# Mixture-of-experts layers: norm, first expert, gather and mixing rearranged around their stage borders

**Profiler page.** How to read it: one execution, slowest core, us unless ns; L and a number is a source line. 1 busy time by engine, 2 the same in 40 slices (tenths; PEclk the granted TensorE clock), 3 DMA queues, 4 the chain that set the end, 5 groups by cost and what they waited for, 6 DMA issues and landing times. The chain is left out here.

```text
span 2385.3 us, 36214 instructions
## 1 busy us (share of the span) xinstructions
PE 2142.3 (90%) x12334; PEld 1754.9 (74%) x12334; DVE 1684.5 (71%) x2810; ACT 1376.9 (58%) x2157; POOL 278.5 (12%) x357
## 2 busy tenths in 40 slices
PE   4999899989997999978889699998599998799995
PEld 3899876679996666657667477787487886677774
DVE  4885545568746488987764589997638774699995
ACT  2664414456546245666552578876457863588883
POOL 0000000000000056456400001110100000011100
PEclk8999999999999999998999799999799997899997
DMA  6455341265542766620012399999322221699992
GB/s 221 160 185 176 120 150 54 84 234 192 171 155 80 261 233 230 235 92 1 2 64 87 137 350 391 386 389 354 112 92 72 79 89 53 250 397 394 394 397 104
DMA packets 127302, 454.97 MB, mean 191 GB/s; under 512 B 13872, under 2 KB 17840, under 8 KB 127024
## 3 DMA queue, kind: packets, MB, share of 16 engines
q1 hardware_dynamic: 116208, 413.14, 47.1%
q0 software_dynamic: 10944, 39.85, 4.4%
HBM read 431.97 MB, written 20.97 MB: 190 GB/s over the span
## 5 line engine op out<-in xcount | busy, mean ns | idle before, releaser
L2755 DVE TENSOR_TENSOR moe_w_lo<-ring,moe_w_hi 128x1024 fp32r<-128x1024 f32 x384 | 462.5, 1221 | 60.3 <-ACT moe_w_hi L2693 55.3
L2693 ACT CAST moe_w_hi<-ring 128x1024 fp32r<-128x1024 f32 x384 | 399.0, 1049 | 129.6 <-PE ps L236 119.9
L373 DVE TENSOR_TENSOR ffn_w_lo<-ring,ffn_w_hi 128x1024 fp32r<-128x1024 f32 x132 | 161.0, 1222 | 101.3 <-ACT ffn_w_hi L325 101.1
L234 PE MATMUL ps<-moe_w_hi,moe_own 128*128 128x512 f32 x512 | 214.0, 418 | 12.1 <-DVE moe_own L2762 11.1
L235 PE MATMUL ps<-moe_w_lo,moe_own 128*128 128x512 f32 x512 | 205.1, 401 | 0.0
L236 PE MATMUL ps<-moe_w_hi,moe_own 128*128 128x512 f32 x512 | 205.1, 401 | 0.0
L325 ACT CAST ffn_w_hi<-ring 128x1024 fp32r<-128x1024 f32 x132 | 137.4, 1044 | 107.5 <-PE ps L236 107.5
L234 PE MATMUL ps<-ffn_h_hi,ffn_w_hi 128*128 128x256 f32 x608 | 173.3, 285 | 11.1 <-DVE ffn_w_lo L373 11.1
L235 PE MATMUL ps<-ffn_h_lo,ffn_w_hi 128*128 128x256 f32 x608 | 172.0, 283 | 0.0
L236 PE MATMUL ps<-ffn_h_hi,ffn_w_lo 128*128 128x256 f32 x608 | 172.0, 283 | 0.0
L234 PE MATMUL ps<-ffn_hid,ffn_w_hi 128*128 128x256 f32 x448 | 130.7, 292 | 13.6 <-DVE ffn_w_lo L373 9.7
(11 more groups left out here) (560 smaller groups left out, 5641.6 us busy)
## 6 DMA issues: line engine op xcount, KB each, us to landing
ring<-in_weights SPq DMA_DIRECT2D x766, 512.0 KB, 5.4
expert_rows<-moe_y POOLq DMA_DIRECT2D x32, 512.0 KB, 7.2
token_rows<-moe_token_rows SPq DMA_DIRECT2D x6, 512.0 KB, 3.3
sq<-in_cmp_w SPq DMA_DIRECT2D x1, 2048.0 KB, 8.2
both<-in_x SPq DMA_DIRECT2D x1, 1024.0 KB, 6.1
both<-in_context SPq DMA_DIRECT2D x1, 1024.0 KB, 8.3
out<-both SPq DMA_DIRECT2D x4, 256.0 KB, 2.2
cols<-in_cols SPq DMA_DIRECT2D x1, 720.5 KB, 9.0
```

The lines of the kernel that those rows point to most:

```text
L234: pe.matmul(out, w_hi, x_hi, start=start, stop=False)
L373: dve.tensor_tensor(w_lo[:, u % WB], k.ring[:, (first + u) % RING], w_hi[:, u % WB], ALU.subtract).then_inc(w_split, 1)
L2693: act.copy(w_hi[:, j % WB].rearrange("p h f -> p (h f)"), k.slot(act, first + GU + j, e).rearrange("p a f -> p (a f)")).then_inc(w_rounded, 1)
L2755: dve.tensor_tensor(w_lo[:, j % WB].rearrange("p h f -> p (h f)"), k.ring[:, (first + GU + j) % RING].rearrange("p a f -> p (a f)"), w_hi[ ...
```

**Starting point.**

| what | value |
|---|---|
| time, median of 3 runs | 2383.14 us (2382.57 to 2384.45) |
| profiled execution | 2387.04 us, span 2385.3 us |
| mean granted TensorE clock | 0.949 |
| TensorE busy | 2142.3 us (90%) |
| VectorE busy | 1684.5 us (71%) |
| ScalarE busy | 1376.9 us (58%) |

**Computes.**

```python
def rmsnorm_2(x, g):
    y = x * rsqrt(mean(x * x, axis=-1, keepdims=True) + EPS)
    return y * g
...
# N_EXPERTS = 16, TOP_K = 2, D_EXPERT = 512, D_MODEL = 1024
# h = rmsnorm_2(x, g) * (1 + scale) + shift
# out = sum over a token's two experts of share * (silu(h @ w_gate) * (h @ w_up)) @ w_down
# x = x + gate * out
```

**Patch.** It has six parts. (1) The squares, sums, root and reciprocal of the route's norm move into the end of the mixer before it, while that mixer's output tiles still come. (2) The wait for the stored token rows moves from the end of the route to the first gather. (3) The first expert's token parts get a buffer of their own (`own_first`), so that the second expert's rows are turned and split during the first expert's up product and not behind it. (4) The rows of a token's lower-numbered expert are gathered during the last expert, ahead of the last expert's store on the same queue; the combine gathers the other rows alone and mixes in another order of operands. (5) In the combine all parts are mixed and turned before the sums. (6) In the odd mixer, the first three weight splits are laid between the norm's tiles.

```diff
 def moe_route
-                sp.wait_ge(rows_stored, 16 * tt_n)
-                norm_tensor(k, pe, norm, n)
-                norm_scalar(k, act, norm, xin, n)
-                mod_norm_vector(k, dve, norm, x, segs, gain, n, made)
+                mod_norm_vector(k, dve, x, segs, gain, made)
...
 def even_out
+                def x_sum(m):
+                    pe.wait_ge(x_squared, m + 1)
+                    mm = pe.matmul(k.ps[:, NORM_BANK, :], k.ones[:, :], k.sq[:, m, :], start=(m == 0), stop=(m == KD - 1))
...
+                    if n >= KD + 2:
+                        x_sum(n - KD - 2)
+                for m in range(KD - 2, KD):
+                    x_sum(m)
...
+                def x_square(m):
+                    act.wait_ge(freed, KD + m + 1)
+                    act.activation(k.sq[:, m, :], x[:, m, :], ACT.Square).then_inc(x_squared, 1)
...
+                act.wait_ge(x_summed, 1)
+                act.activation(k.root[:, :], k.ps[:, NORM_BANK, :], ACT.Sqrt, scale=1.0 / D, bias=k.eps[:, 0:1]).then_inc(x_rooted, 1)
...
+                dve.wait_ge(x_rooted, 1)
+                dve.reciprocal(k.rstd[:, :], k.root[:, :])
...
 def moe_experts
+                pool.wait_ge(rows_stored, 16 * tt_n)
                 for e in range(2):
                     fetch(e)
                 for e in range(-1, EXPERTS):
+                    if e == EXPERTS - 1:
+                        pool.wait_ge(rows_picked, 1)
+                        pool.wait_ge(y_stored, 16 * (EXPERTS - 1))
+                        for tt in range(tt_n):
+                            pool.indirect_dma_start(out=lower[:, tt, :], out_offset=None, in_=y_hbm[0:(EXPERTS - 1) * P, :],
+                                                    in_offset=bass.IndirectOffsetOnAxis(ap=pick[:, 1, tt:tt + 1], axis=0)
+                                                    ).then_inc(got_lower[tt], 16)
...
+                        of = own if down else own_first
                         for t in range(GU):
-                            slot(e, at + t, (own[:, 0, t, :], own[:, 1, t, :]), UP, t == 0, t == GU - 1)
+                            slot(e, at + t, (of[:, 0, t, :], of[:, 1, t, :]), UP, t == 0, t == GU - 1)
+                            if not down and t < 2:
+                                turn_in(s, i + 1, t)
...
-                    else:
-                        for half in range(2):
-                            turn_in(s, i + 1, half)
...
-                        split(e, 8, 9, 10, 11, 12, 13, 14)
+                        split(e, 8, 9, 10)
+                        round_own(e + 2, 0)
+                        split(e, 11)
+                        round_own(e + 2, 1)
+                        split(e, 12, 13, 14)
                         gate(e, GU + KE)
                         split(e, 15)
-                        for half in range(2):
-                            round_own(e + 2, half)
...
 def moe_combine
                 for tt in range(tt_n):
-                    for c, to in enumerate((rows, other)):
-                        pool.indirect_dma_start(out=to[:, tt, :], out_offset=None, in_=y_hbm,
-                                                in_offset=bass.IndirectOffsetOnAxis(ap=pick[:, c, tt:tt + 1], axis=0)
-                                                ).then_inc(got[tt], 16)
+                    pool.indirect_dma_start(out=rows[:, tt, :], out_offset=None, in_=y_hbm,
+                                            in_offset=bass.IndirectOffsetOnAxis(ap=pick[:, 0, tt:tt + 1], axis=0)
+                                            ).then_inc(got[tt], 16)
...
-                for tt in range(PER):
-                    turn(tt)
-                if len(segs) > 1:
-                    turn(PER)
-                    sums(0, range(KD // 2))
-                    turn(PER + 1)
-                    sums(0, range(KD // 2, KD))
-                sums(len(segs) - 1, range(KD))
+                for tt in range(tt_n):
+                    turn(tt)
+                for j in range(len(segs)):
+                    sums(j)
...
                 def mix(tt):
                     dve.wait_ge(scaled, tt + 1)
-                    dve.scalar_tensor_tensor(rows[:, tt, :], other[:, tt, :], share[:, 1, tt:tt + 1], rows[:, tt, :],
+                    dve.wait_ge(got[tt], 16)
+                    dve.scalar_tensor_tensor(rows[:, tt, :], rows[:, tt, :], share[:, 0, tt:tt + 1], lower[:, tt, :],
...
 def odd_mixer
+                    for m in range(KD):
+                        pe.wait_ge(x_squared, m + 1)
+                        mm = pe.matmul(k.ps[:, 0, 0:T], k.ones[:, :], k.sq[:, m, 0:T], start=(m == 0), stop=(m == KD - 1))
+                    mm.then_inc(x_summed, 1)
...
-                    first_splits()
-                    mod_norm_high(k, act, shift, made, h_hi, rounded, by_column=True)
+                    split(0)
+                    mod_norm_high(k, act, shift, made, h_hi, rounded, by_column=True,
+                                  behind=lambda t: split(t) if 0 < t < WB else None)
...
-                    for n in range(O0 + WB, NS):
-                        split(n)
+                    for m in range(KD):
+                        split(O0 + WB + m)
+                        act.wait_ge(x_made, m + 1)
+                        act.activation(k.sq[:, m, 0:T], x[:, m, T:T2], ACT.Square).then_inc(x_squared, 1)
+                    act.wait_ge(x_summed, 1)
+                    act.activation(k.root[:, 0:T], k.ps[:, 0, 0:T], ACT.Sqrt, scale=1.0 / D, bias=k.eps[:, 0:1]).then_inc(x_rooted, 1)
...
+                    dve.wait_ge(x_rooted, 1)
+                    dve.reciprocal(k.rstd[:, 0:T], k.root[:, 0:T])
```

More of the change, by code:

```diff
@@ L1458, in mod_keep, with mod_norm_vector @@
     return last
[L1461 to L1465, removed]
+def mod_norm_vector(k, dve, x, segs, gain, made):
     for t in range(KD):
@@ L1494, in token_order, with mod_norm_high @@
     return of.rearrange("p (r w) -> p r w", r=ROWS) if by_column and j else of
-def mod_norm_high(k, act, shift, made, h_hi, rounded, by_column=False):
+def mod_norm_high(k, act, shift, made, h_hi, rounded, by_column=False, behind=None):
     for t in range(KD):
@@ L1502, in mod_norm_high, with mod_norm_split @@
                            bias=shift[:, t, j:j + 1]).then_inc(rounded, 1)
-def mod_norm_split(k, dve, x, gain, shift, made, rounded, h_hi, h_lo, h_split, by_column=False):
+        if behind:
+            behind(t)
+def mod_norm_split(k, dve, x, gain, shift, made, rounded, h_hi, h_lo, h_split, by_column=False, behind=None):
     for t in range(KD + 1):
@@ L1511, in mod_norm_split @@
                                          ALU.mult, ALU.mult).then_inc(made, 1)
+            if t == 0 and behind:
+                behind(0)
         if t:
@@ L1517, in mod_norm_split @@
             last.then_inc(h_split, 1)
+            if t < KD and behind:
+                behind(t)
 def cf_order():
@@ L2309, in _ @@
                         next_splits(4 + t // 4)
+                def x_square(m):
+                    act.wait_ge(freed, KD + m + 1)
+                    act.activation(k.sq[:, m, :], x[:, m, :], ACT.Square).then_inc(x_squared, 1)
+                act.activation(k.root[:, 0:1], k.eps[:, 0:1], ACT.Sqrt)
                 for n in range(6, NS):
                     next_splits(n)
+                    if n > KD:
+                        x_square(n - KD - 1)
+                x_square(KD - 1)
+                act.wait_ge(x_summed, 1)
+                act.activation(k.root[:, :], k.ps[:, NORM_BANK, :], ACT.Sqrt, scale=1.0 / D, bias=k.eps[:, 0:1]).then_inc(x_rooted, 1)
             @block.vector
@@ L2383, in moe @@
     rows_hbm, y_hbm = hbm
+    rows_stored = k.ctx.enter_context(nc.semaphore(f"{name}_rows_stored"))
+    got_lower = [k.ctx.enter_context(nc.semaphore(f"{name}_got_lower{t}")) for t in range(tt_n)]
+    lower = k.sq[:, :, :].rearrange("p a b -> p (a b)").rearrange("p (t d) -> p t d", d=D)
     with ExitStack() as local:
@@ L2419, in moe_route @@
         top = sb("top", [P, 4, tt_n])
-        with stage_semaphores(nc, f"{name}_route", *NORM_SEMS, "made", "ready", "routed", "scored", "score_turned", "picked",
-                              "placed", "counted", "turned", "kept", "rows_stored") as sems, nc.Block(name=f"{name}_route", no_gpsimd_drain=True) as block:
-            norm, (made, ready, routed, scored, score_turned, picked, placed, counted, turned, kept, rows_stored) = sems[:4], sems[4:]
+        with stage_semaphores(nc, f"{name}_route", "made", "ready", "routed", "scored", "score_turned", "picked",
+                              "placed", "counted", "turned", "kept") as sems, nc.Block(name=f"{name}_route", no_gpsimd_drain=True) as block:
+            made, ready, routed, scored, score_turned, picked, placed, counted, turned, kept = sems
             UNITS, BANKS = 2 * tt_n, 4
@@ L2535, in _, with moe_experts @@
                 tt_(late[:, :, :], late[:, :, :], comb[:, :, :], ALU.mult)
```

(46 more changed lines are left out.)

41 lines of the change are left out of this document (19 added, 22 removed).

**Predicted.** Dependent chains across stage borders, where TensorE waits, were taken to bound the kernel. Terms of 4 + 0.5 + 1.6 + 5 + 2.7 + 3 + 4, about 21 us, gave 2362 us, with 2353 to 2370 holding it 8 times in 10.

**Effect.** Faster: a run takes 0.76% less time than it did.

| what | before | after |
|---|---|---|
| time, median | 2382.86 us (2379.72 to 2384.45) | 2366.53 us (2363.3 to 2368.01) |
| ratio after/before, 95% interval | | 0.9924 [0.9908, 0.994] |
| profiled execution | 2387.04 us | 2367.23 us |
| mean granted TensorE clock | 0.949 | 0.951 |

What follows compares the result with a forecast made beforehand.

Steps and rivals of the forecast that it cites:

- First route's norm: Before the first mixture: 14.4 us from last x update to first scaled tile becomes about 7; sums cost 3; net 4 us.
- Second route's norm: In the odd mixer: the same norm move gives about 2.5 us, chained weight splits take some 2 back; 0.5 us.
- The rows' wait: Before the experts: without the wait for stored rows the 2.73 us gap falls to 1.1 us; 1.6 us.
- First expert's parts: Second expert's start: transposes inside the loop save about 2 us per mixture; with some half-clock start perhaps spared, together 5 us.
- The hoped-for spared clock: At the second expert's start: a shorter pause may spare some half-clock start, counted within the 5 us for both mixtures.
- Odd mixer's start: Odd mixer's first product: two of three weight splits leave the chain ahead of it; 2.7 us.
- Last combine: At the end: one gather less (1.29 us), no scaling (1.15 us) and half the later queue give 3 us.
- First combine: First, four-part combine: some 5 us, less 1 to 2 us if early gathers delay the last store; 4 us.
- The strongest way to a slower kernel: Sums and chained splits stall mixers' output products about 15 us, early gathers delay the last store; about 2390 us; slower 0.02.

**Why the prediction was mostly right, and where its terms failed.**

**The outcome.** The kernel became faster by 16.3 us (2382.86 to 2366.53) because chains of dependent work at the stages' borders became shorter while TensorE's work stayed nearly the same (busy 2142.3 before, 2135.6 after). The main part lies at the start of the two mixtures of experts: norm, wait for the stored rows and first expert's parts together took 11.9 us less of the 19.8 us between the profiled executions (5.2 + 1.5 + 4.3 + 0.8). Some of this belongs to the executions: these stretches took 191.0 to 192.9 us in the four kernels that have all three parts and 200.6 and 202.9 in the two that have none, so 7.7 to 11.9 us are shown. The last combine gave 4.0, the first 2.1, the odd mixer 0.5. The second mixture's other experts took 1.4 less, which no part explains. With the combine's two parts alone (early gathers and new order of mixing, put on the kernel before) the kernel took 0.9973 [0.9956, 0.999] of the time before, with everything 0.9924 [0.9908, 0.994]: by these ratios and by the stretches the larger part is outside the combines.

The forecast of 2362 us rested on a sum of 21 us. The reading that a border's wait counts nearly in full held; several terms were of the wrong size, and their errors partly cancelled. The sizes shown below add up to some 13 to 15 us and not to 21, so that the forecast came near the measured 16.3 is in part luck.

- **First route's norm, 4 us forecast: 0.4 to 0.9 shown.** The way from the last update of x to the first scaled tile fell as forecast, to 6.8 us; with the norm alone put back it was 12.8. The failed step is the price of the sums in the mixer's gapless products: six at two passes near 0.25 us each were assumed, 3 us in all. Each stretched an output tile from 5.44 to 6.35 us, 0.91 us, and the last eight tiles took 4.6 us longer; only five stood ahead of the last update. The trace of the kernel before showed eight such sums in 8.73 us, 0.88 each at full clock. The rest of the route was another 1.05 us longer in that pair of profiles, 0.6 to 0.7 in four other kernels with the move. Altogether the start took 68.99 us, against 69.42 with the norm put back, and 68.5 to 68.7 in those four. That the start shrank by 5.2 us against the kernel before is mostly not the norm: 3 us of it showed between two executions of the same code (74.21 us, and 71.26 in the kernel with the combine's parts alone), whose sums ran 8.73 and 7.13 us and whose scores 9.97 and 8.61. The other 2.3 are the rows' wait and the norm.
- **Second route's norm, 0.5 us forecast: 2.5 to 3.4 shown** (39.61 us with the norm put back, 36.2 in three kernels with the move and 37.1 in two). Weight splits chained behind the squares were priced at 2 us; up to the mixer's last products the stretch grew by at most 0.5 us (15.44 to 15.95).
- **The rows' wait, 1.6 us forecast: 1.8 to 1.9 shown**, by the gap ahead of the experts: 2.71 us where the wait is in its old place, 0.83 where it is moved.
- **First expert's parts, 5 us forecast: about 2 shown.** With the buffer taken away the second expert began 0.9 us later in the first mixture and 1.0 in the second. The wait fell from 4.17 to 2.98 us, and then the hidden product itself sets it. The hoped-for spared clock hardly came: in the second mixture three products ran at 0.39 to 0.48 us behind the 2.98 us, and then they still slowed, to 0.57 and 0.63.
- **Odd mixer's start, 2.7 us forecast: 3.0 at the start, 0.5 at the mixer's end.** The first product waited 7.40 instead of 10.43 us. But later in the mixer a wait for ScalarE of 2.92 us, the same in all kernels, was followed in the changed kernel by 0.70 of the clock instead of 1.00, with 64 matmuls in 10 us instead of 86; three more of the five kernels with the earlier start show it too. The way from the first product to the first update of x grew from 282.4 to 285.0 us. With the splits alone put back it was 282.5, and the kernel took 2367.16 us, the same as with everything. Why the clock fell there is open: no run moved that wait by itself.
- **Last combine, 3 us forecast: 4.0 shown.** With the lower rows gathered late it took 24.29 us instead of 21.12, so 3.2 are the early gathers, and the other 0.8 come with the new order of scaling and mixing. (The 5.4 us that the prediction read behind the second gather's issue end where the scaling begins; the first mix began 6.6 us behind it.)
- **First combine, 4 us forecast: 2.1 in the profiled pair.** In five kernels with the early gathers ahead of the last store it took 32.3 to 35.8 us, mean 34.2, against 35.25 before. The failed step is the delay of the last store, taken as 1 to 2 us of a gain of 5. The four early gathers need the 15th expert's store, and that landed 6.9 us after its issue, while the core's DMA moved 323 GB/s in all; in the second mixture it landed after 2.9 us. So the four stood ahead of the last store and held its issue 1.8 to 4.4 us, and then it landed 6.8 to 7.2 us after its issue, 1.24 us behind the landing of the last of them, where it took 2.9 without them. From the last copy to the combine's first gather that made 10.4 to 13.1 us, against 4.7 before: 5.7 to 8.4 us later. What the first combine gained came from elsewhere: with the gathers late it took 31.76 us, so that the new order of gathers, scaling, mixing and sums alone gave 3.5, and the early gathers took 1.4 of them back. With the store ahead of the gathers it took 30.33 us; that kernel took 2361.33 us, though its interval of ratios (0.988 to 0.9946) overlaps that of the whole change.

The strongest way to a slower kernel, stalled mixers and a late last store with 2390 us, named two mechanisms that are both there: the sums cost 4.6 us in one mixer, and the combine's first gather came up to 8.4 us later. In the profiled kernel neither exceeds what the same part gives: the norm's way is 6.0 us shorter, and the early gathers give 3.2 us in the last combine against the 1.4 lost in the first. Its 2390 us don't follow from its one stated size: 2362 and 15 make 2377.

The 3.5 us between 19.8 and 16.3 belong to the executions that were profiled: that of the kernel before was 4.2 us above its median, that of the changed one 0.7.

The stretches of one part are read from one profile of each kernel, and the times of the four kernels with one part put back (2365.73 to 2368.1 us) are at most 1.6 us from that of the whole change, whose own runs differ by 4.7. So the sizes of single parts are shown by the trace, not by the times.

**What to carry to other kernels.**

Work moved out of a border into a stage without gaps was paid there at its full price, so take that price from a row of the same instruction in the trace, type included. Before a transfer is put early on a queue, see what it waits for and what stands behind it: here the store on which the next block waits was issued later and landed later, and it belonged ahead. And look at the next pause behind a gain: an earlier start may be lost there to the clock, so compare stretches by the same instructions up to the end of the stage.

**What the runs showed of the hardware.**

- **The price of a sum in f32.** One 128x512 sum took 0.91 us among products that stand 0.23 us apart in the same rows: 4.0 times. The Trainium skill, in "FP8 and Floating Point Precision", section "TensorE Precision Notes", says that true FP32 goes through the array in four passes; the trace agrees, with 0.91 against 0.23 us.
- **The clock behind a short wait.** After 2.92 us of waiting TensorE was granted 1.00 in one kernel and 0.70 over the next 10 us in another (in part at the lower of its levels, 1.2 of 2.4 GHz), with the same work of 7.1 us in the 10 us before. In the profiles of this study it fell behind that wait in four of eight: in none of the three with the odd mixer's old start, in four of the five with the earlier one.
- **A store beside other traffic.** A store of one expert's results (512 KB) landed 6.9 us after its issue while the core moved 323 GB/s, and after 2.9 us at 180 GB/s. Issued on GpSimd's queue right behind four gathers it landed after 6.8 to 7.2 us in five kernels, 1.23 to 1.25 us behind the landing of the last gather; issued ahead of them, or without them, after 2.9 us. The Trainium skill, in "DMA: Bandwidth & Descriptors", section "Issuing engines are not separate DMA queues", says that transfers of all issuing engines run on the same 16 engines and interleave. The trace fits this: these windows run from a store's issue to its landing, and the DMA share was 0.85 and 0.82 where it landed late, 0.43 and 0.44 where it landed early. The first three are of the changed kernel (the 15th store of the first mixture, that of the second, the last store of the first), the fourth is the last store of the first mixture with the lower rows gathered late:

```profile
core 0: us, PE busy (x) PEld busy (x) DVE busy (x) ACT busy (x) POOL busy (x), PEclk, DMA share, GB/s
1650.77:1657.66 6.89, 5.92 (x19) 4.70 (x20) 3.08 (x17) 0.19 (x1) 0.53 (x1) 0.75 0.85 323
2329.37:2332.28 2.91, 1.93 (x8) 1.61 (x9) 2.15 (x13) 0.20 (x1) 0.53 (x1) 1.00 0.43 180
1663.17:1669.98 6.81, 0.00 (x0) 0.00 (x0) 0.00 (x0) 0.00 (x0) 0.58 (x2) 0.50 0.82 264
```

```profile
1655.16:1658.04 2.88, 0.00 (x0) 0.00 (x0) 0.00 (x0) 0.00 (x0) 0.53 (x1) 1.00 0.44 182
```
